# A hybrid encoder step on eight cores: score pairs of the last attention in the last query unit, division by a diagonal in the transposing product, and another order of the first work

## The diff under test

In the attention of layer 1 the scores of the first two steps are issued inside the last query unit. GpSimd no longer divides the exponentials: it multiplies the identity by the reciprocals of the sums, and the transpose is a matmul with that diagonal. VectorE's copy out of PSUM comes first in its step. The first halves of the first four units of the output projection are issued in the last four steps of the attention. At the start, the first weight unit is loaded ahead of the frames and the table of parameters in two parts; the high and low parts of a quarter are made ahead of the sums of squares of the one before; the masks are converted later; TensorE begins with 26 products that nobody reads. `table_for` runs a function on one element, before a Sqrt or an Exp is needed.

```diff
@@ -225,6 +225,7 @@
         v1f = inside("v1f", [P, O_V, 2, P])
         E2 = inside("E2", [P, E2_N, 2, O_W])
         PT = inside("PT", [P, 2, 4, P])
+        RD = at("rdiag", rx + 4 * KT * N0 + 4 * KT * N1, [P, 2, 2, P])
         xq = inside("xq", [P, KT, N1])
         cosf, sinf = inside("cosf", [P, N0]), inside("sinf", [P, N0])
...
@@ -363,13 +366,15 @@
                     lo_done(sp, n - NR)
                 sp.dma_start(wraw[:, n % NR], io["w"][n]).then_inc(S(f"w_in{n % NR}"), 16)
 
-            sp.dma_start(par[:, :], io["par"]).then_inc(S("oddin"), 16)
+            sp.dma_start(par[:, 0:P_CW], io["par"][:, 0:P_CW]).then_inc(S("x_first"), 16)
+            weight(0)
             sp.dma_start(xraw[:, 0, 0:4], io["xt"][:, 0, 0:4]).then_inc(S("x_first"), 16)
-            weight(0)
             sp.dma_start(xraw[:, 0, 4:KT], io["xt"][:, 0, 4:KT]).then_inc(S("x_in0"), 16)
             weight(1)
             for q in range(1, 4):
                 sp.dma_start(xraw[:, q], io["xt"][:, q]).then_inc(S(f"x_in{q}"), 16)
+                if q == 2:
+                    sp.dma_start(par[:, P_CW:NPAR], io["par"][:, P_CW:NPAR]).then_inc(S("oddin"), 16)
             weight(2)
             weight(3)
             weight(4)
@@ -587,8 +592,10 @@
             pool.dma_start(out["v1"], v1[:, 1:4:2, 0, :]).then_inc(S("st"), 16)
             for q in range(O_N):
                 pool.wait_ge(S("o_rd"), q + 1)
-                e = E2[:, q % E2_N]
-                tt(e, e, rd2[:, q % 2, :].unsqueeze(2).to_broadcast([P, 2, O_W]), ALU.mult).then_inc(S("o_norm"), 1)
+                if q >= 2:
+                    pool.wait_ge(S("o_tr"), q - 1)
+                tt(RD[:, q % 2], ident[:, :].unsqueeze(1).to_broadcast([P, 2, P]), rd2[:, q % 2, :].unsqueeze(2).to_broadcast([P, 2, P]),
+                   ALU.mult).then_inc(S("o_norm"), 1)
 
             pool.wait_ge(S("c_init"), 4 * FT)
             pool.dma_start(out["edge"], edge[:, :, :, :]).then_inc(S("st"), 16)
@@ -600,6 +607,10 @@
 
             def identity(dst, src, scale=1.0, bias=0.0):
                 return nc.scalar.activation(dst, src, ACT.Identity, scale=scale, bias=bias)
+
+            def table_for(func):
+
+                nc.scalar.activation(unread[0:1, 0:1], epsT[0:1, 0:1], func)
 
             def weights_to(n):
 
@@ -615,7 +626,7 @@
 
             def x_hi(q, name, first, end):
 
-                act.wait_ge(S(name), 16)
+                act.wait_ge(S(name), 32 if name == "x_first" else 16)
                 for k in range(first, end):
                     identity(nhi[:, k, QUART * q:QUART * (q + 1)], xraw[:, q, k], scale=col(P_NA0 + k)).then_inc(S("x_hi"), 1)
 
@@ -643,19 +654,19 @@
 
             act.wait_ge(S("c_ones"), 1)
             identity(lam2[:, 0:1], epsT[:, 0:1])
-            act.wait_ge(S("oddin"), 16)
+            weights_to(0)
             x_hi(0, "x_first", 0, 4)
-            weights_to(0)
             x_hi(0, "x_in0", 4, KT)
             weights_to(1)
+            x_hi(1, "x_in1", 0, KT)
             squares(0)
-            x_hi(1, "x_in1", 0, KT)
+            x_hi(2, "x_in2", 0, KT)
             squares(1)
-            x_hi(2, "x_in2", 0, KT)
+            x_hi(3, "x_in3", 0, KT)
             squares(2)
-            x_hi(3, "x_in3", 0, KT)
+            weights_to(2)
             squares(3)
-            weights_to(2)
+            act.wait_ge(S("oddin"), 16)
             for q in range(4):
                 root(q)
...
@@ -772,6 +783,7 @@
                 for u, step in UO_AT.items():
                     if j == step:
                         weights_to(u)
+            table_for(ACT.Sqrt)
             so_square(A_H - 1)
             so_roots()
             weights_to(UO0 + 4)
@@ -859,12 +871,14 @@
 
 
             own = nc.s_assert_within(act.value_load(shift[0:1, 0:1]), SHIFTS[0], SHIFTS[-1], skip_runtime_bounds_check_because="the host lays out one of SHIFTS")
+            table_for(ACT.Sqrt)
             for k in range(KT):
                 square(1, k)
                 identity(xhi[:, k, :], H[:, k, :], scale=col(P_NA1 + k)).then_inc(S("xn_hi"), 1)
             norm_root(1)
             for k in range(KT):
                 identity(xq[:, k, :], H[:, k, bass.ds(own, N1)], scale=col(P_NA1 + k)).then_inc(S("xq"), 1)
+            table_for(ACT.Exp)
 
             act.wait_ge(S("w_used"), UK1)
...
@@ -903,6 +917,7 @@
                 nc.scalar.copy(v1f[:, v].rearrange("p b c -> p (b c)"),
                                v1.rearrange("p i b c -> p (i b c)")[:, bass.ds(first, O_W)]).then_inc(S("v1_f"), 1)
 
+            query_hi(KT - 3)
             for q in range(O_N + 5):
                 if 4 <= q < O_N + 4 and q % 2 == 0:
                     i = q - 4
@@ -988,21 +1004,23 @@
                 dve.wait_ge(S("rt0"), q + 1)
                 nc.vector.reciprocal(rstd0[:, cols], rstd0[:, cols]).then_inc(S("rb0"), 1)
 
-            dve.wait_ge(S("oddin"), 16)
+            weights_to(0)
+            dve.wait_ge(S("x_first"), 32)
             x_lo(0, 0, 4)
-            weights_to(0)
             x_lo(0, 4, KT)
             weights_to(1)
+            x_lo(1)
             square_sums(0)
+            x_lo(2)
+            square_sums(1)
+            x_lo(3)
+            square_sums(2)
+            weights_to(2)
+            square_sums(3)
             dve.wait_ge(S("mask_in"), 32)
             nc.vector.tensor_copy(masks[:, :], mstage[:, :]).then_inc(S("mask"), 1)
-            x_lo(1)
-            square_sums(1)
-            x_lo(2)
-            square_sums(2)
-            x_lo(3)
-            square_sums(3)
-            weights_to(2)
+            dve.wait_ge(S("oddin"), 16)
+            dve.wait_ge(S("mask"), 1)
             for q in range(4):
                 inverse(q)
             weights_to(4)
@@ -1319,6 +1337,33 @@
                 stt(zs[:, t % 2, 0:N1], PS[:, 2 + t % 4, QSW:QSW + N1], col(P_BSW + t), sinq1[:, :], ALU.add, ALU.mult) \
                     .then_inc(S("q_sin"), 1)
 
+            def soft(q):
+
+                if 4 <= q < O_N + 4 and q % 2:
+                    i = q - 4
+                    dve.wait_ge(S("o_tr"), i + 1)
+                    if i >= 2:
+                        dve.wait_ge(S("o_pv"), i - 1)
+                    nc.vector.tensor_copy(PT[:, 1].rearrange("p b r -> p (b r)"), PS[:, 5, :]).then_inc(S("o_tev_v"), 1)
+                if q < O_N:
+                    dve.wait_ge(S("o_s"), q + 1)
+                    nc.vector.tensor_reduce(m2[:, q % 2, :], PS[:, q % 3, :].rearrange("p (j n) -> p j n", j=2), AX_X, ALU.max,
+                                            negate=True).then_inc(S("o_m"), 1)
+                    dve.wait_ge(S("o_m"), 3 * q + 1)
+                    tt(nm2[:, q % 2, :], m2[:, q % 2, :], by_group(nsink, q), ALU.min).then_inc(S("o_m"), 1)
+                if 1 <= q <= O_N:
+                    dve.wait_ge(S("o_e"), q)
+                    tt(den2[:, (q - 1) % 2, :], sum2[:, (q - 1) % 2, :], es2[:, (q - 1) % 2, :], ALU.add).then_inc(S("o_den"), 1)
+                if q < O_N:
+                    dve.wait_ge(S("o_m"), 3 * q + 2)
+                    tt(snk2[:, q % 2, :], by_group(sinkb, q), nm2[:, q % 2, :], ALU.add).then_inc(S("o_m"), 1)
+                if 1 <= q <= O_N:
+                    i = q - 1
+                    dve.wait_ge(S("o_den"), i + 1)
+                    if i >= 2:
+                        dve.wait_ge(S("o_norm"), i - 1)
+                    nc.vector.reciprocal(rd2[:, i % 2, :], den2[:, i % 2, :]).then_inc(S("o_rd"), 1)
+
             def key1_lo(g):
 
                 dve.wait_ge(S("k1_hi"), 2 * g + 3)
@@ -1354,37 +1399,17 @@
                     nc.vector.tensor_copy(v1[:, :, 0, :], v_ps).then_inc(S("v1_ev"), 1)
                     nc.vector.tensor_copy(v1[:, 0:2, 1, :], v_ps[:, 2:4]).then_inc(S("v1_ev"), 1)
                     nc.vector.tensor_copy(v1[0:64, 2, 1, :], v_ps[64:P, 3]).then_inc(S("v1_ev"), 1)
+                if t >= 6:
+                    soft(t - 6)
                 if t >= 2:
                     query1_lo(t - 2)
             query1_sin(KT - 1)
 
-            for q in range(O_N + 4):
-                if q < O_N:
-                    dve.wait_ge(S("o_s"), q + 1)
...
-                if 4 <= q < O_N + 4 and q % 2:
-                    i = q - 4
-                    dve.wait_ge(S("o_tr"), i + 1)
-                    if i >= 2:
-                        dve.wait_ge(S("o_pv"), i - 1)
-                    nc.vector.tensor_copy(PT[:, 1].rearrange("p b r -> p (b r)"), PS[:, 5, :]).then_inc(S("o_tev_v"), 1)
-                if q < 2:
-                    query1_lo(KT - 2 + q)
+            query1_lo(KT - 2)
+            for q in range(2, O_N + 4):
+                soft(q)
+                if q == 2:
+                    query1_lo(KT - 1)
             out_projection(1)
             norm_inverse(2)
...
@@ -1426,6 +1451,16 @@
                     last = nc.tensor.matmul(dst, w[:, k], src[:, k, :], start=k == 0, stop=k == KT - 1)
                 last.then_inc(S("w_used"), 1)
 
```

(118 more changed lines are left out.)

## What the kernel has to compute

```python
def rmsnorm(x, g):
    xf = x.astype(jnp.float32)
    y = xf * lax.rsqrt(jnp.mean(xf * xf, axis=-1, keepdims=True) + EPS)
    return (y * g.astype(jnp.float32)).astype(x.dtype)

def sink_attend(q, k, v, sink, mask):
    s = jnp.einsum('...qkgd,...jkd->...kgqj', q, k).astype(jnp.float32) * (C_DH ** -0.5)
    if mask is not None:
        s = jnp.where(mask, s, -jnp.inf)
    sk = jnp.broadcast_to(sink.astype(jnp.float32)[:, :, None, None], s.shape[:-1] + (1,))
    p = jax.nn.softmax(jnp.concatenate([s, sk], axis=-1), axis=-1)[..., :-1]
    return jnp.einsum('...kgqj,...jkd->...qkgd', p.astype(v.dtype), v)

def odd_mixer(h, pos, k_cache, v_cache, w_in, b_in, w_out, sink):
    z = h @ w_in + b_in
    q, k, v = jnp.split(z, [C_HEADS * C_DH, C_HEADS * C_DH + C_KV * C_DH], axis=-1)
    q, k = rope(q ...), rope(k ...)
    ...                                    # sink_attend over a window of 128 keys and the own chunk of 64
    return o @ w_out, k_all[:, -C_CACHE:], v_all[:, -C_CACHE:]

```

## The kernel as it stood

| | |
|---|---|
| time, three runs | 747.29, 756.08, 801.55 us (median 756.08) |
| the profiled execution | 747.89 us, span of its slowest core 746.3 us |
| spans of the eight cores | 739.9 to 746.3 us |
| TensorE busy | 675.0 us (90%) |
| VectorE busy | 457.9 us (61%) |
| ScalarE busy | 341.6 us (46%) |
| GpSimd busy | 126.8 us (17%) |
| chain that ended last | PE 62%, DVE 16%, issue 8%, POOL 5%, ACT 5%, DMA 2% |

### Profiler output for the unedited kernel

One profiled execution on the slowest core, in us unless ns is written; L12 is line 12 of the kernel. 1 busy time (PEld: TensorE's weight loads), 2 busy tenths in 40 slices (PEclk: granted clock), 3 DMA queues, 4 the chain that ended last, 5 costly groups with the idle time before them and its releaser, 6 DMA issues.

```text
span 746.3 us, 14049 instructions; the slowest of 8 cores (739.9 to 746.3 us)
## 1 busy us (share of the span) xinstructions
PE 675.0 (90%) x4570; PEld 636.4 (85%) x4570; DVE 457.9 (61%) x925; ACT 341.6 (46%) x710; POOL 126.8 (17%) x164
## 2 busy tenths in 40 slices
PE   3799999858889999989999999999976799999995
PEld 3788879746778899989999999998965699999995
DVE  3882214778763758797787887888575215444444
ACT  5664326656753646344444355445635334222222
POOL 2276305668300010010000000000043100000000
PEclk9899999988989999999999999999995899999998
DMA  8933223221231344345433444334960078888800
GB/s 263 242 100 111 66 54 129 85 79 29 57 100 57 98 153 154 114 142 156 141 119 129 163 142 170 142 142 149 314 227 7 1 232 274 284 275 287 275 16 36
DMA packets 28887, 106.56 MB, mean 143 GB/s; under 512 B 3568, under 2 KB 3760, under 8 KB 28304
## 3 DMA queue, kind: packets, MB, share of 16 engines
q1 hardware_dynamic: 26976, 98.83, 40.8%
q0 software_dynamic: 1840, 6.83, 3.4%
HBM read 101.65 MB, written 2.49 MB: 140 GB/s over the span
## 4 chain that ended last, share of the span: by engine, by line
PE 62%; DVE 16%; issue 8%; POOL 5%; ACT 5%; DMA 2%; DVEq 0%; ACTq 0%; SPq 0%; POOLq 0%
PE PS L1405 25%; PE PS L1426 15%; PE PS L1483 6%; DVE wlo L956 6%; PE PS L1707 6%; DVE conv L959 4%; PE PS L1599 2%; DMA wraw<-w 2%; ACT whi L613 1%; POOL pooled L421 1%; POOL wsum L421 1%; PE PS L1649 1%; DVE v1T L956 1%; PE PS L1805 1%; PE PS L1524 1%
## 5 line engine op out<-in xcount | busy, mean ns | idle before, releaser
L956 DVE TENSOR_TENSOR wlo<-wraw,whi 128x1024 fp32r<-128x1024 f32 x90 | 111.5, 1250 | 41.8 <-ACT whi L613 41.8
L1405 PE MATMUL PS<-xhi,whi 128*128 128x322 f32 x368 | 116.4, 316 | 0.0
L1405 PE MATMUL PS<-xhi,wlo 128*128 128x322 f32 x368 | 114.5, 311 | 0.0
L1405 PE MATMUL PS<-xlo,whi 128*128 128x322 f32 x368 | 114.3, 311 | 0.0
L613 ACT CAST whi<-wraw 128x1024 fp32r<-128x1024 f32 x92 | 94.1, 1043 | 23.9 <-PEq L1488 10.7
L1426 PE MATMUL PS<-x,wbig 128*128 128x140 f32 x704 | 87.5, 283 | 0.0
L1426 PEld LDWEIGHTS PS<-x,wbig 128*128 128x128 f32 x704 | 85.4, 190 | 0.0
L1405 PEld LDWEIGHTS PS<-xlo,whi 128*128 128x128 f32 x368 | 69.9, 190 | 0.4
L1405 PEld LDWEIGHTS PS<-xhi,whi 128*128 128x128 f32 x368 | 69.3, 188 | 0.4
L1405 PEld LDWEIGHTS PS<-xhi,wlo 128*128 128x128 f32 x368 | 69.7, 189 | 0.0
L1405 PE MATMUL PS<-nhi,whi 128*128 128x256 f32 (+3 forms) x160 | 53.7, 335 | 16.6 <-DVE wlo L956 12.3
(11 more groups left out here) (241 smaller groups left out, 1411.1 us busy)
## 6 DMA issues: line engine op xcount, KB each, us to landing
wraw<-w SPq DMA_DIRECT2D x92, 512.0 KB, 3.8
wbig<-w SPq DMA_DIRECT2D x82, 512.0 KB, 5.1
xraw<-xt SPq DMA_DIRECT2D x3, 1024.0 KB, 16.0
whi<-whi SPq DMA_DIRECT2D x6, 256.0 KB, 3.4
resid<-xf POOLq DMA_DIRECT2D x1, 1288.0 KB, 9.2
xraw<-xt SPq DMA_DIRECT2D x2, 512.0 KB, 7.2
out_v<-values POOLq DMA_DIRECT2D x1, 768.0 KB, 7.1
invc<-invc POOLq DMA_DIRECT2D x1, 644.0 KB, 4.3
```

Source lines behind the costliest of these rows:

```text
L956: return nc.vector.tensor_tensor(dst, a, b, op)
L1405: last = nc.tensor.matmul(dst, w, x, start=start and i == 0, stop=stop and i == 2, skip_group_check=check)
```

## Timing with the edit

Change in run time: -3.0%.

The kernel takes 727.55 us (median of four runs, 727.00 to 728.31) against 747.05 us for the fastest run of the kernel before. The ratio is 0.970, with a 95% interval of 0.9616 to 0.9783: faster by 3%. Executions in which the cores of one die ran longer at a lower granted clock, as the one of 801.55 us before the change, are left out of every ratio. The forecast was 733 us, between 723 and 745.

The account below looks back on a forecast made before the run. Bound by TensorE, busy 90% of the span, except at the start and in layer 1's attention; 747 - 5 - 7 - 2 - 2 = 731 us, stated as 733 for possible low-clock loss, 8 times in 10 between 723 and 745.

Parts of the forecast that it names:

- the start: Start of the kernel: splitting frames before summing squares nearly removes TensorE's 3.74 us wait, clock raised beforehand; 5 us off.
- the attention's steps and entry: Layer 1's attention: nine steps go from about 3.9 us to about 3; with the shorter entry 7 us off.
- half output units moved into the attention: Layer 1's attention: half of four output units, 4 us of records, moves into gaps; 2 us of it counted.
- table loads: Other table loads taken ahead give 2 us more, mostly at the last root.
- in case the clock stayed low: Layer 1's attention: some gain may be lost at the low clock, so 733 us instead of 731.
- this wait as one of three: Layer 1's attention: TensorE waits for a table load (1.28 us), GpSimd's division (1.03) and VectorE's late copy (1.53 in one step).
- nine steps: Steps of layer 1's attention, forecast to go from about 3.9 us each to about 3.
- way to a slower kernel: Clock low throughout layer 1's attention: nine steps cost 1.5 us more each, moved halves cost 4; near 757 us.
- The division by a diagonal: Layer 1's attention: GpSimd multiplies a diagonal of half the size; true f32 products replace transposes, 0.9 us a step.
- the four products: True f32 products replacing transposes in each attention step: 0.9 us, at the low clock 1.8 where transposes took 1.05.
- The step on the spare products: Start of the kernel: spare matmuls have the clock up before the first real one; part of the 5 us.

## Review

### Why the prediction was right in its total, and where its steps missed

The forecast was 733 us (723 to 745) and the kernel took 727.55 us, 19.5 us below the fastest run of the kernel before. The forecast's sum took off 5 us for the start, 7 for the attention's steps and entry, 2 for half output units moved into the attention and 2 for table loads, and gave 2 us back in case the clock stayed low. Direction and range held. The parts came out otherwise: by stages of the profiles the start gave 4.05 us instead of 5, the attention with the output projection 12.3 instead of 9, the two other stages with a table load 2.2 instead of 2, and 2.25 us came in a stage that the forecast didn't name. One gain that it counted, the diagonal, was a cost, so the total owes part of its nearness to errors that offset each other.

**The main cause** is the attention of layer 1 with its output projection: 12.3 of the 21 us by which the spans became shorter, 76.3 to 64.0 us from the first query product to the last of the projection (the stretch). Within it the largest part is that VectorE copies the transposed tiles out of PSUM before it waits for the next scores. In the kernel before TensorE waited three times for that copy, 1.53, 2.16 and 1.81 us on one core, and the granted clock was 0.50 to 0.70 through the steps. With only this copy moved ahead in the kernel before, the stretch fell by 8.0 us and the kernel took 739.9 us; with only this copy moved back in the kernel after, the stretch grew by 6.2 us and the kernel took 733.3 us. The forecast named this wait as one of three; it did not see that it outweighs the others.

**The steps were mis-sized.** The forecast had nine steps go from about 3.9 us to about 3. Core 5 shows 3.8 us a step before (566.07 to 581.33 us, four steps) and 2.3 after (558.76 to 567.98, four steps). The forecast's own arithmetic did not close either: nine times 0.9 us is 8.1, more than the 7 us that it took for the steps and the shorter entry together. And its way to a slower kernel priced a step at the low clock at 1.5 us more, where its own figures for the four products, 1.8 against 1.05 us, give 0.75; the kernel never came there.

**The division by a diagonal** was counted among the gains, since GpSimd multiplies half as many elements (0.61 instead of 1.03 us). That step was wrong. GpSimd works three steps ahead of the transposes and nothing in the steady state waited for it; the two waits in the kernel before (3.09 and 1.02 us) were in the entry, and there the smaller product on GpSimd saves 0.4 us (a wait of 4.77 us instead of 5.18). With the old division and plain transposes in the kernel after, the stretch was 61.85 us, 2.15 us shorter than with the diagonal, and the kernel took 725.7 us. The forecast's price for the products was about right (0.9 us a step at full clock, 1.05 measured, and transposes take 0.60), but it was set against a gain that is 0.4 us in all.

**The clock.** The forecast feared that the products would stand at the low clock. It came out at 0.95 and 1.00 in the steps. That is not the products' doing: with transposes back the window from 553 to 563 us shows 0.96, and with the copy late and the products in place it fell to 0.82 and 0.83 on one core. That core's figure overstates it. With the copy late the three waits for it add up to 5.05 us on seven cores; on two cores the clock stayed at 1.00 all the same, and their stretch grew by 4.7 us; on the six cores where it fell it grew by 6.2. So the waits are the larger part and the clock adds about 1.5 us. The forecast left room for a low clock but not for the time that a low clock held before the change (0.50 to 0.70) would give back. Undoing the four parts one by one adds to 8.85 us of 12.3. That the rest is an interplay through the clock is argued, not shown by a run of its own, and some 2 us of it can lie in the kernel before, whose stretch came out at 74.5 instead of 76.3 us when only the start was changed.

**The entry** (two score pairs inside the last query unit, the exponential's table loaded earlier) is worth 3.9 us: with it undone the stretch was 67.9 us and the kernel took 731.2 us. It didn't end the waiting there: TensorE still stands for 4.77 us before the first diagonal, and behind that the products run at the low clock. The trace shows the reciprocals ready at 549.9 us and GpSimd busy with query work and a store until 553.9. It is the same kind of fault of order as VectorE's; no run changed it.

**The moved halves** were forecast at 2 us and are worth 0.9: with whole units after the attention the stretch was 64.9 us and the kernel took 727.6 us, the same. Once the waits are gone the last steps have little room, and 4.2 us of products stand in one place instead of the other.

**The start** was forecast at 5 us. In the two profiles it is 4.05 us, and the start alone on the kernel before took 742.3 us, with the last sum of squares 4.7 us earlier. Order is what the trace shows at work: VectorE begins the second quarter's low parts 2.9 us earlier and the wait of 3.74 us is gone. The step on the spare products, that the clock would be up before the first real one, came true on some cores only. In the kernel before the first real product took 0.55 us on all eight cores and its followers 0.41, where they take 0.28 later. After the change it took 0.36 us and its followers 0.28 on the four cores where the spare products ended 1.1 to 2.3 us ahead of it (two of them lost some of the clock before 20 us), but 0.44 to 0.55 on the four where that gap was 3.3 to 3.7 us. The slowest core is one of these: granted clock 0.66 from 10 to 20 us. The kernel without the spare products was not run, so what they are worth stays open.

**The table loads** were forecast at 2 us. Before the last root the load of 1.28 us is gone from ScalarE's chain and the stage is 1.2 us shorter; the output projection of layer 0 is 1.0 us shorter, with its root's load taken ahead. The Trainium skill, page "ScalarE: Activation LUTs", section "What ACT_TABLE_LOAD costs", gives about 1283 ns for the load and about 1380 ns of drain beside it, 2.66 us for a switch. The load agrees with this case's 1283 ns; 1.2 us less at the end of the kernel is all that taking it off the path gave, so here the measurement counts and the drain does not show. Nor does it in the kernel before where ScalarE works without a break: the load at 143.00 us begins as the instruction before it ends, and the next one starts at 144.29.

**Not foreseen** were 2 us in the FFN of layer 0, where the change touches nothing: the granted clock was 0.83 to 0.88 between 325 and 335 us on every core before and 1.00 on every core after, behind waits of VectorE's additions that are alike (2.07 and 2.06 us on one core). The start alone left the low clock on seven cores (258.5 us for the stage) and VectorE's copy alone left it on all (259.2); all kernels with the table loads ahead in layer 0 are without it (257.0). What of them it hangs on was not tried.

### What to carry to other kernels

In a pipeline across engines, look at the order inside the engine that serves two stages: a copy that the matrix engine needs now should stand ahead of work that waits for the next input. Before moving a division onto TensorE, look how long anything waits for the engine that does it now; here it was 0.4 us in nine steps, and the products cost more. Price a wait on TensorE at its length first, and add what the clock may lose behind it as a second term that not every core pays (4.7 and 1.5 us here). Do not add up fillers and shorter waits as if both could have the same idle time. And read more than one core before a figure is called typical.

### What the runs showed of the hardware

- Three waits of TensorE of 1.49, 1.82 and 1.74 us in some 20 us of attention brought the granted clock down on five cores and left it at 1.00 on two; on the last core, where the first two waits were the same and the third was 0.39 us, it was 0.82 and 0.83. Without these waits, and with the same products, it was 0.95 and 1.00.
- A row of spare products that ended 3.7 us before the first real one did not keep the clock: on that core it was 0.70 of full speed from 10 to 15 us and 0.62 from 15 to 20 us, and the first product took 0.55 us. Where the row ended 1.2 and 1.6 us ahead of it, the clock was 1.00 and the first product took 0.36 us.
- The granted clock of a window can read 1.00 over products that are slow: at the start of the kernel before, behind 11.65 us without any product, it is 1.00 from 10 to 20 us, and the products took 0.41 us up to 15.0 us and 0.28 from 15.2 us on.
- Four f32 transposes of 128x128 take 0.60 us at full clock and 1.05 at half; the same four as products with a diagonal take 1.05 us at full clock and 2.05 at half.
